# Zero rows under the short operands of attention and recurrence products

**Profile.** How to read it: one execution, slowest core, us unless ns; L and a number is a source line. 1 busy time by engine, 2 the same in 40 slices (tenths; PEclk the granted TensorE clock), 3 DMA queues, 4 the chain that set the end, 5 groups by cost and what they waited for, 6 DMA issues and landing times.

```text
span 4753.7 us, 37085 instructions
## 1 busy us (share of the span) xinstructions
PE 3800.1 (80%) x11412; PEld 2164.3 (46%) x11412; DVE 3131.9 (66%) x6068; ACT 771.7 (16%) x1320; POOL 1789.2 (38%) x1567
## 2 busy tenths in 40 slices
PE   7767877796588896876986967689988999999980
PEld 2434644454363454543553535544444444444440
DVE  1132112211688558796666989978888888888897
ACT  1041001101230122112222214410000000010100
POOL 0000000000466335665211322246666666666564
PEclk9865786798799555987556977789999999999995
DMA  6101220233899657998435766689999999999997
GB/s 253 67 18 60 87 75 28 71 103 142 298 363 349 211 189 242 349 403 320 145 114 168 240 217 199 189 322 409 410 407 401 409 408 399 406 401 409 399 389 260
DMA packets 434554, 1227.28 MB, mean 258 GB/s; under 512 B 39740, under 2 KB 160700, under 8 KB 430276
## 3 DMA queue, kind: packets, MB, share of 16 engines
q0 software_dynamic: 221184, 805.40, 45.1%
q1 hardware_dynamic: 106176, 209.81, 12.5%
q10 hardware_dynamic: 107024, 210.04, 11.9%
HBM read 1158.71 MB, written 66.39 MB: 258 GB/s over the span
## 4 chain that ended last, share of the span: by engine, by line
PE 20%; DMA 18%; DVE 17%; POOL 9%; issue 8%; ACT 2%; SPq 0%; DVEq 0%; POOLq 0%; ACTq 0%
DMA expert_rows<-in_expert_u,expert_index 12%; POOL expert_rows L2760 9%; PE ps_all L2171 5%; PE ps_all L1793 3%; PE ps_all L1796 2%; DVE acc L2977 2%; PE ps_all L1830 2%; DMA expert_rows<-in_expert_v,expert_index 2%; PE ps_all L1594 2%; DVE keep L2443 2%; DVE expert_rows L2961 2%; PE ps_all L2470 1%; PE ps_all L2194 1%; PE ps_all L1822 1%; DVE half_index L2850 1%
## 5 line engine op out<-in xcount | busy, mean ns | idle before, releaser
L2760 POOL DMA_INDIRECT expert_rows<-in_expert_v,expert_index x768 | 891.6, 1161 | 1020.0 <-DVE acc L2977 430.8
L2760 POOL DMA_INDIRECT expert_rows<-in_expert_u,expert_index x768 | 887.4, 1155 | 724.8 <-DVE acc L2977 318.8
L2961 DVE CUSTOM_DVE_ANT_0 expert_rows<-expert_rows,h_rows_sb 128x1024 f32<-128x1024 f32 x768 | 923.5, 1224 | 167.5 <-DMA expert_rows<-in_expert_u,expert_index 157.3
L2977 DVE SCALAR_TENSOR_TENSOR acc<-expert_rows,weights,acc 128x1024 f32<-128x1024 f32 x756 | 937.6, 1290 | 25.0 <-DMA expert_rows<-in_expert_v,expert_index 22.1
L2490 PE MATMUL ps_all<-branchT,side 128*128 128x512 f32 x1536 | 720.1, 620 | 96.8 <-DVE side L2455 93.0
L2481 PE MATMUL ps_all<-hT,branchT 128*128 128x384 f32 x2048 | 703.8, 498 | 59.6 <-ACT side L2425 45.4
L2481 PEld LDWEIGHTS ps_all<-hT,branchT 128*128 128x128 f32 x2048 | 398.3, 195 | 373.5 <-issue 144.2
L2490 PEld LDWEIGHTS ps_all<-branchT,side 128*128 128x128 f32 x1536 | 302.2, 199 | 472.6 <-issue 331.7
L2171 PE MATMUL ps_all<-hT,side 128*128 128x384 f32 x1152 | 399.2, 505 | 48.2 <-ACT hT L2252 20.9
L2171 PEld LDWEIGHTS ps_all<-hT,side 128*128 128x128 f32 x1152 | 225.8, 198 | 210.0 <-issue 27.8
L2470 PE MATMUL ps_all<-keep 128*128 128x128 f32 x768 | 143.9, 354 | 73.3 <-DVE keep L2443 46.8
(11 more groups left out here) (401 smaller groups left out, 4659.9 us busy)
## 6 DMA issues: line engine op xcount, KB each, us to landing
branchT<-in_expert_uT ACTq DMA_DIRECT2D x128, 512.0 KB, 7.2
branchT<-in_expert_vj ACTq DMA_DIRECT2D x128, 512.0 KB, 9.6
w_mod_ring<-in_w_mod SPq DMA_DIRECT2D x12, 2048.0 KB, 9.8
gate_rows<-branchT ACTq DMA_DIRECT2D x12, 2048.0 KB, 9.8
keep<-gate_rows ACTq DMA_DIRECT2D x32, 768.0 KB, 11.9
side<-in_w_blk SPq DMA_DIRECT2D x40, 512.0 KB, 6.2
expert_rows<-in_expert_u,expert_index POOLq DMA_INDIRECT x768, 13.0
expert_rows<-in_expert_v,expert_index POOLq DMA_INDIRECT x768, 11.1
```

The costliest lines, as they stand in the source:

```text
L2760: pool.indirect_dma_start(rows[:, r % ROWS, :], None, io[table], bass.IndirectOffsetOnAxis(ap=eidx[:, q % 3, k:k + 1], axis=0)).then_inc(r ...
L2961: dve.tensor_tensor_reduce(rows[:, r % ROWS, :], rows[:, r % ROWS, :], h2[:, :], 1.0, 0.0, ALU.mult, ALU.add, dot[:, j, k:k + 1]).then_inc ...
L2977: dve.scalar_tensor_tensor(own, rows[:, r % ROWS, :], wgt[:, j, k:k + 1], own, ALU.mult, ALU.add).then_inc(row_used, 1)
```

**Timings so far.**

- profiled execution: 4755.63 us (span of the instructions 4753.7)
- runs: 4762.98, 4752.75, 4748.34 us
- TensorE busy: 3800.1 us, 80% of the span
- VectorE busy: 3131.9 us, 66%
- GpSimd busy: 1789.2 us, 38%
- ScalarE busy: 771.7 us, 16%
- granted TensorE clock, mean: 0.813 of full speed
- DMA: 1227.28 MB, mean 258 GB/s

**Computes.**

```python
def fox_attend(q, F_q, q_pos, k, v, F_k):          # 8 heads x 64
    s = einsum('blhd,bshd->bhls', q, k) * 64 ** -0.5
    s = s + F_q[..., None] - F_k[:, :, None, :]      # F: running sum of log forget gates
    p = softmax(where(causal, s, -1e30))
    return einsum('bhls,bshd->blhd', p, v)

def mlstm_chunk(carry, inp):                         # 4 heads x 128, chunk by chunk
    dmat = where(causal, bcum[:, None] - bcum[None] + it[None], -1e30)
    m = maximum(dmat.max(-1), m0 + bcum)
    w, a = exp(dmat - m), exp(m0 + bcum - m)
    ws = w * (q @ k.T)
    h = (ws @ v + a * (q @ C0)) / maximum(abs(ws.sum(-1) + a * (q @ n0)), exp(-m))
    ...                                              # new C, n, m

def peer(x, ...):                                    # 8 heads, 16 of 16384 experts each
    g = softmax(best 16 product-key scores)
    return sum(g * gelu(expert_u[idx] @ x) * expert_v[idx])

def trunk_layer(x, ...):
    ha, hb = token_mix(...)                          # fox and mlstm beside each other
    merged = sigmoid(ga) * (ha @ w_pa) + sigmoid(gb) * (hb @ w_pb)
    x = x + gt1 * (merged @ w_o)
    return x + gt2 * peer(norm(x))
```

**Change tried.** Every product of attention and recurrence named above gets 128 rows. `negF` and `rows` become 128 rows high and are cleared once by a new phase on VectorE; the selectors take all 128 rows of `head_rows`. The queries of a pair are kept twice, once for each head, with zeros in the other head's 64 rows, and are multiplied with all 128 rows of the keys. In the first attention VectorE clears and copies; in later attention SyncE loads each 64-row part by a DMA of its own and VectorE clears the other parts once for each chunk, in a new beat "blank". The streams' selector products (L763, L766) stay as they are.

```diff
+def phase_blank(nc, spans):
+    ...
+        @block.vector
+        def _(dve):
+            for span in spans:
+                dve.memset(span, 0.0).then_inc(done, 1)
+            dve.wait_ge(done, len(spans))
@@ phase_attend_prompt
-        qp = m.sb("q_pair", [P, SEQ])
+        qp = m.sb("q_pair", [P, 2, SEQ])
-        sel = m.sb("sel_pair", [AH, 2, P])
+        sel = m.sb("sel_pair", [P, 2, P])
-                pool.tensor_copy(sel[:, :, :], head_rows[0:AH, bass.ds(p * 2, 2), :]).then_inc(staged_sel, 1)
+                pool.tensor_copy(sel[:, :, :], head_rows[:, bass.ds(p * 2, 2), :]).then_inc(staged_sel, 1)
-                        pe.matmul(ps_s[:, u % 2, lo:lo + n], qp[rows, t * P:(t + 1) * P], kp[rows, lo:lo + n],
+                        pe.matmul(ps_s[:, u % 2, lo:lo + n], qp[:, hh, t * P:(t + 1) * P], kp[:, lo:lo + n],
-                pe.wait_ge(staged_qk, p * 2 + 2)
+                pe.wait_ge(staged_qk, p * 3 + 5)
+            for hh in range(2):
+                dve.memset(qp[(1 - hh) * AD:(2 - hh) * AD, hh, :], 0.0).then_inc(staged_qk, 1)
...
-                dve.tensor_copy(qp[:, :], blk(0)).then_inc(staged_qk, 1)
+                for hh in range(2):
+                    own = slice(hh * AD, (hh + 1) * AD)
+                    dve.tensor_copy(qp[own, hh, :], qk[own, bass.ds(p, 1), 0:SEQ].rearrange("p o t -> p (o t)")).then_inc(staged_qk, 1)
@@ phase_mlstm
-        sel = m.sb("sel_head", [BH, P])
+        sel = m.sb("sel_head", [P, P])
-                pool.tensor_copy(sel[:, :], head(head_rows[0:BH], h)).then_inc(staged, 1)
+                pool.tensor_copy(sel[:, :], head(head_rows, h)).then_inc(staged, 1)
@@ class Later
-        sp.dma_start(q[:, 0, :], self.q_rows[:, p, lo:lo + 2 * P]).then_inc(loaded, 16)
-        if self.NL > 2:
-            sp.dma_start(q[:, 1, 0:P], self.q_rows[:, p, lo + 2 * P:lo + 3 * P]).then_inc(loaded, 16)
+        for hh in range(2):
+            own = slice(hh * AD, (hh + 1) * AD)
+            for i in range(self.NL):
+                sp.dma_start(self.slot(q, hh, i)[own], self.q_rows[own, p, lo + i * P:lo + (i + 1) * P]).then_inc(loaded, 16)
...
+    def slot(self, q, hh, i):
+        n = hh * self.NL + i
+        return q[:, n // 2, n % 2 * P:(n % 2 + 1) * P]
+    def vector_blank(self, dve):
+        for q, _, _ in self.pair:
+            for hh in range(2):
+                other = slice((1 - hh) * AD, (2 - hh) * AD)
+                for i in range(self.NL):
+                    dve.memset(self.slot(q, hh, i)[other], 0.0).then_inc(self.s.blanked, 1)
...
+            if b == 0:
+                pe.wait_ge(self.s.blanked, self.past["blanked"] + 4 * self.NL)
-                queries = q[half, i // 2, i % 2 * P:(i % 2 + 1) * P]
-                pe.matmul(out[:, lo:lo + n], self.head_rows[0:AH, 2 * p + hh, :], self.negF[:, lo:lo + n], start=True, stop=False)
+                queries = self.slot(q, hh, i)
+                pe.matmul(out[:, lo:lo + n], self.head_rows[:, 2 * p + hh, :], self.negF[:, lo:lo + n], start=True, stop=False)
...
-                    pe.matmul(out[:, lo + whole:lo + n], queries, k[half, (lo + whole) // 256, 0:n - whole], start=False, stop=not last)
+                    pe.matmul(out[:, lo + whole:lo + n], queries, k[:, (lo + whole) // 256, 0:n - whole], start=False, stop=not last)
-            sel = self.head_rows[0:BH, h, :]
+            sel = self.head_rows[:, h, :]
@@ side_beats
+        beats.append((("blank", c), 0, 0, 2, 1))
@@ phase_experts, VectorE's beats
+                    if kind == "blank":
+                        if c == 0:
+                            dve.wait_ge(project.blk_psum, Project.BLOCKS)
+                            for j in range(2):
+                                dve.wait_ge(project.row_stored[j], (Project.ROWS + 1 - j) // 2 * 16)
+                        else:
+                            dve.wait_ge(rest[0].s.main_psum, Rest.SCORE)
+                        L.vector_blank(dve)
+                        yield
@@ build
-        negF = keep[0:AH, 1536:1536 + SEQ]
-        rows = keep[0:BH, 2560:2560 + 2 * T].rearrange("p (n t) -> p n t", n=2)
+        negF = keep[:, 1536:1536 + SEQ]
+        rows = keep[:, 2560:2560 + 2 * T].rearrange("p (n t) -> p n t", n=2)
+        phase_blank(nc, (keep[:, 1536:4864],))
```

More of the change, by code:

```diff
@@ L106, in _ @@
             sp.wait_ge(loaded, 16)
+def phase_blank(nc, spans):
+    with ExitStack() as ctx:
+        done = Mem(nc, ctx).sem("blanked")
+        block = ctx.enter_context(nc.Block())
+        @block.vector
[3 more added lines that the diff above has]
+            dve.wait_ge(done, len(spans))
 def phase_modulation(nc, io, modT, A1, A2, hT, ident, ones):
@@ L542, in _ @@
                     dve.wait_ge(lf_ready, 1)
-                    s.did(dve.tensor_tensor_scan(negF[:, :], one[:, :], lf[0:AH, 0:SEQ], 0.0, ALU.mult, ALU.subtract))
+                    s.did(dve.tensor_tensor_scan(negF[0:AH, :], one[:, :], lf[0:AH, 0:SEQ], 0.0, ALU.mult, ALU.subtract))
             s.settle()
@@ L619, in scores @@
                         pe.wait_ge(exp_done, p * U + u - 1)
-                    rows = slice(hh * AD, (hh + 1) * AD)
                     for lo in range(0, (t + 1) * P, 512):
@@ L890, in _ @@
             s.did(dve.scalar_tensor_tensor(neg_m[:, :], b[:, :], -1.0, M[:, :], ALU.mult, ALU.subtract))
-            s.did(dve.tensor_scalar(rows[:, 0, :], M[:, :], -1.0, None, ALU.mult))
+            s.did(dve.tensor_scalar(rows[0:BH, 0, :], M[:, :], -1.0, None, ALU.mult))
             s.did(dve.tensor_tensor(chunks(u_end), chunks(u), chunks(M)[:, :, P - 1:P].to_broadcast([BH, NPT, P]), ALU.subtract))
@@ L898, in _ @@
             s.settle()
-            s.did(dve.tensor_tensor(chunks(rows[:, 1, :]), m0p[:, :].unsqueeze(2).to_broadcast([BH, NPT, P]), chunks(M), ALU.subtract))
-            s.did(dve.tensor_tensor(streams(rows[:, 1, :]), m0s[:, :].unsqueeze(2).to_broadcast([BH, NB, LS]), streams(M), ALU.subtract))
+            s.did(dve.tensor_tensor(chunks(rows[0:BH, 1, :]), m0p[:, :].unsqueeze(2).to_broadcast([BH, NPT, P]), chunks(M), ALU.subtract))
+            s.did(dve.tensor_tensor(streams(rows[0:BH, 1, :]), m0s[:, :].unsqueeze(2).to_broadcast([BH, NB, LS]), streams(M), ALU.subtract))
             s.settle()
@@ L1656, in __init__ @@
         self.pair_loaded, self.head_loaded = m.sems("l_pair_loaded", 2), m.sems("l_head_loaded", 2)
-        self.ghb_loaded, self.c_stored = m.sem("l_ghb_loaded"), m.sem("l_c_stored")
+        self.ghb_loaded, self.c_stored, self.blanked = m.sem("l_ghb_loaded"), m.sem("l_c_stored"), m.sem("l_blanked")
         one = lambda *names: (m.sem("l_" + n) for n in names)
@@ L1713 @@
     COUNTED = BY_BEAT + BY_BATCH + BY_TILE + BY_HEAD
-    ONCE = ("tail", "pair_loaded", "head_loaded", "ghb_loaded", "c_stored")
+    ONCE = ("blanked", "tail", "pair_loaded", "head_loaded", "ghb_loaded", "c_stored")
     def totals(self):
@@ L1721, in totals @@
         counts.update({name: BH for name in self.BY_HEAD})
-        counts.update(tail=self.TAIL * BH, pair_loaded=2 * self.pair_parts(), head_loaded=2 * 64, ghb_loaded=16)
+        counts.update(blanked=4 * self.NL, tail=self.TAIL * BH, pair_loaded=2 * self.pair_parts(), head_loaded=2 * 64, ghb_loaded=16)
         return counts
@@ L1754, in pair_parts @@
     def pair_parts(self):
-        return 16 * (4 if self.NL > 2 else 3)
+        return 16 * (2 * self.NL + 2)
+    def slot(self, q, hh, i):
[7 more added lines that the diff above has]
+                    dve.memset(self.slot(q, hh, i)[other], 0.0).then_inc(self.s.blanked, 1)
     def sync_head(self, sp, h):
@@ L1786, in scores @@
                 pe.wait_ge(self.s.exp_done, self.past["exp_done"] + b - 1)
-            half = slice(hh * AD, (hh + 1) * AD)
             out = ps[:, 2 * (b % 2):2 * (b % 2) + 2, :].rearrange("p b t -> p (b t)")
@@ L1791, in scores @@
                 last = lo + n == (t + 1) * P
-                queries = q[half, i // 2, i % 2 * P:(i % 2 + 1) * P]
-                pe.matmul(out[:, lo:lo + n], self.head_rows[0:AH, 2 * p + hh, :], self.negF[:, lo:lo + n], start=True, stop=False)
+                queries = self.slot(q, hh, i)
+                pe.matmul(out[:, lo:lo + n], self.head_rows[:, 2 * p + hh, :], self.negF[:, lo:lo + n], start=True, stop=False)
                 whole = n // 256 * 256
                 if whole:
-                    pe.matmul(out[:, lo:lo + whole].rearrange("p (n t) -> p n t", t=256), queries, k[half, lo // 256:(lo + whole) // 256, :],
+                    pe.matmul(out[:, lo:lo + whole].rearrange("p (n t) -> p n t", t=256), queries, k[:, lo // 256:(lo + whole) // 256, :],
                               start=False, stop=whole == n and not last)
                 if whole < n:
-                    pe.matmul(out[:, lo + whole:lo + n], queries, k[half, (lo + whole) // 256, 0:n - whole], start=False, stop=not last)
+                    pe.matmul(out[:, lo + whole:lo + n], queries, k[:, (lo + whole) // 256, 0:n - whole], start=False, stop=not last)
```

**Forecast.** TensorE, at its low clock, was taken to bound later attention. Terms -76 - 58 - 30 - 16 - 3 + 9 = -174 us from 4755.6 gave 4582, less 2.9 for the median, rounded 4580 us; range 4540 to 4665.

**After the run.** New time over old: 0.9602, so faster.

The changed kernel takes 4563.77 us (median of four runs, 4558.68 to 4577.09) against 4754.14 before: a ratio of 0.9602, with a 95% interval of 0.9576 to 0.9628. The forecast was 4580, the range 4540 to 4665. The profiled execution took 4577.09 (span 4575.2), 13 above its median, so stages are compared span against span: 4753.7 - 4575.2 = 178.5, where my sum said 174.

What follows compares the result with a forecast made beforehand.

Steps and rivals of the forecast that it cites:

- The mechanism: Attention and recurrence: few-row products keep TensorE's clock at its lower level, 1.2 of 2.4 GHz; zero-padding to 128 rows raises it.
- Rival A: Whole kernel: the clock stays low and only product spacing improves, -66 us, 4687 us; chance 0.09.
- rival C: Score products: padded ones lose a weight-load overlap, +41 us with the additions, 4794 us; chance 0.03.
- Rival B: Whole kernel: the clock flickers as VectorE's selections starve TensorE, -120 us, 4633 us; chance 0.18.
- my signs: Later attention's chunks, if right: clock 0.8 or more, VectorE over 80% busy, row max waits some 30 us a chunk.
- First chunk: Later attention, 24 beats, 243.4 us: VectorE's 136.2 us plus waits ends last at 167, -76 us (bounds -107 and 0).
- the wait of 1.3 us a beat: Both later-attention chunks: VectorE's remaining wait for scores per beat, taken as 1.3 us between 0 and 4.8.
- Second chunk: Later attention, 16 beats, 212.9 us: VectorE's 134.4 us plus waits gives 155, -58 us (bounds -79 and 0).
- First attention: 24 units, 135.4 us: TensorE's products save 52, partly lost to the ScalarE and VectorE chain, -30 us (bounds -12 and -52).
- First recurrence: 16 steps, 134.7 us: each step's scores fall by 1.1 to 1.7 us, -16 us (bounds -8 and -28).
- Later recurrence: 20 steps, 118.7 us: VectorE's work covers TensorE, so only -3 us (bounds 0 and -22).
- What is added: New clearing phase +3.7 us, first attention's clears and copies +2.1, later loads and odd rest; together +9 (bounds +5 and +24).

Runs made afterwards that it cites:

- Experiment 1: Changed kernel with both score products of prompt and later attention back at one height of 64 rows, recurrences still padded: 4722.4 us, ratio 0.9937.
- experiment 7: Kernel before the change, with only ScalarE's order changed so that selections' exponentials come after the next attention beats: 4759.4 us, ratio 1.0008.
- Experiments 5 and 6: Changed kernel, first with 1 to 9 idle products in TensorE's later-attention waits: 4553.6 us; then instead with selections' exponentials later in ScalarE's order: 4544.0 us.
- experiment 11: Changed kernel plus streams' selectors at 128 rows, clearing on GpSimd, dense selections' exponential later on ScalarE, idle products in seven TensorE waits: 4517.4 us.
- experiment 8: Changed kernel with the selectors of both recurrences back at 4 rows, attention keeping 128 rows: 4591.9 us, ratio 0.9656.
- experiments 1 to 3: Changed kernel with both score products at 64 rows: 4722.4 us; only queries back to 64 rows: 4681.2; only selectors back to 8 rows: 4713.5.
- experiment 9: Changed kernel with the streams' selector products also at 128 rows and the clearing moved to GpSimd beside the first projection: 4540.7 us, ratio 0.9551.

**Why the prediction was right, and where its steps were not.**

**The mechanism** held. The lower clock was the price of the few-row products, and zeros padded in do not prevent the higher one. Experiment 1 separates this from spacing: both score products at one height of 64 rows, clock 0.50 to 0.53, and 25 us left of the 178 that the three attention stretches had gained. Rival A (clock low, 4687) and rival C (slower) fell with the profile after; experiment 1 also shows that A's price was too kind: closer spacing gave 25 us in three stretches where I had put 58. Rival B's time (4633) was missed too, but what it described is there in the second chunk, where the clock is 0.78 and falls in the gap shown above. Three of my signs failed in that chunk: a clock of 0.8 or more, VectorE over 80% busy (132.9 of 176.8 us, 75%), and waits of some 30 us (58.6 with the one at the start). In the first chunk all three were met (0.91, 91%, 15.9 us).

The Trainium skill, "TensorE: Matmul & The Clock Gate", section "What's actually happening", ties the clock to how busy the array has recently been. Taken as busy time this does not agree with the runs, 93% busy at 0.50 against 79% at 0.91; its other half, that idle time brings the low level back, agrees with the 3 us stretches above (1.00 ahead of the gap of 8.62 us, 0.50 behind it).

**First chunk**, -76 against -100: the term that failed is the wait of 1.3 us a beat. The waits after the start are 5.2/24 = 0.2; all of VectorE's idle time in the stretch, which 136.2 + 24 x 1.3 had to cover, is 13.7/24 = 0.6, and 4.2 of it lies ahead of the first row max. VectorE's own work fell from 136.2 to 130.6.

**Second chunk**, -58 against -35: the same 1.3, mis-sized the other way. The waits after the start are 31.6/16 = 2.0, and all of VectorE's idle time 43.9/16 = 2.7; 5.9 of it lies ahead of the first row max, for which the sum had no term of its own. I wrote that "long selections on VectorE will let the clock drop now and then; the 1.3 holds that". The drop is real, but I took it for the whole price, and nothing in this term looks at ScalarE, where the selections hold the next exponential. One line of the waits of before, in this stretch, had it:

```profile
ACT dense_gates L2782 <- DVE dense_neg_best L2862: 45.4, 6, 8.4
```

TensorE covered that then (experiment 7). Experiments 5 and 6 each take out part of the 31.6 (14 and 18 us) and overlap: experiment 11, which has both in part, still has 37.8 - 27.1 = 10.7, where their sum would have left nothing. My two chunk terms came to -134 and the chunks to -135: two errors that cancelled, not a good estimate. The rest cancelled likewise: first attention and recurrence gave 21 us more than my terms, the start and everything else lost 18 more, so the total (-178.5 against -174) is closer than its parts.

**First attention**, -30 against -43. TensorE's busy time fell by 48.2, near the 52 I worked out; its idle time rose from 32.0 to 36.8 between these marks. For the chain through ScalarE and VectorE I had held back 22; TensorE's idle time rose by 5.

**First recurrence**, -16 against -23: mis-sized, inside its bounds, confirmed as its own by experiment 8. **Later recurrence**, -3: between these marks +2.2 in the first, but 4.8 and 1.6 us of gain by experiment 8, so the term was fair.

**What is added.** The clearing took 2.83 us, and the issue of the constants behind it came 5.41 later than before, 1.35 of which was there ahead of it:

```profile
149.74 2.83 DVE L118 MEMSET keep<- 128x3328 f32 x1 [7.02 <-PEq L268]
```

So 4.1 where I had 3.7. The 0.6 in it for a phase's entry stood on no row; beside the clearing itself the phase took about 1.2. The two clears of first attention's queries took 0.9 in front of it. SyncE's six issues took 3.84 us, 0.64 each and not 0.43:

```profile
1492.36 3.84 SPq L1766 DMA_DIRECT2D branchT<-q_rows  x6
```

and TensorE's wait in front of the first chunk grew only from 24.9 to 26.4.

**Given back** was little. The new beat shifts VectorE's plan in the last stages: its instructions in the last stage ahead of the dense experts (233.6 us before) went from 240 to 292, and the two stages ahead of it lost 27 and 26. The three together, from the last recurrence on, grew by 3.1 us. The same 292 stand in experiments 1 to 3, whose clock is low, and 240 in experiment 7, which has no such beat, so it is the plan's doing and not the clock's. The dense stage took 1535.5 against 1532.3 us, as forecast. The last stage ahead of it, before and after (VectorE stands third, behind PE and PEld):

```profile
2886.54:3120.15 233.61, 146.07 (x777) 130.80 (x778) 212.09 (x240) 106.26 (x104) 50.97 (x32) 0.75 0.63 186
...
2681.22:2935.05 253.83, 152.93 (x778) 136.09 (x778) 231.08 (x292) 106.15 (x104) 62.90 (x40) 0.69 0.63 189
```

**What to carry to other kernels.**

Where a stretch of matmuls is nearly always busy and its granted clock is still at the low level, look at the rows of the operands, and pad all products of the loop: padding one of two gave between nearly half of the gain and nothing here. Before pricing what remains when a bound goes, read the waits of every engine in that stretch, not only of the two that stand in the chain: here a queue that had been covered, ScalarE's, came next. An idle product in a wait is worth its length only if it ends before the wait does.

**What the runs showed of the hardware that was not expected.**

- How much clock one padded product brings differs by stretch: with one of the two score products padded, first attention stays at 0.50 and 0.51, with both it is at 0.83; in the first chunk it goes 0.50, then 0.64 or 0.66, then 0.91.
- Unequal heights cost time at either level, about 0.10 us a record at the high and 0.14 at the low one. With padded queries only, at the high level (granted 0.99 between 2202 and 2206), and the changed kernel below it:

```profile
2203.45 1.12 PE L1824 MATMUL ps_all<-keep 8*128 8x512 f32 x2
2204.51 1.12 PE L1827 MATMUL ps_all<-branchT 128*128 128x512 f32 x2
...
2137.52 1.02 PE L1824 MATMUL ps_all<-keep 128*128 128x512 f32 x2
2138.38 1.02 PE L1827 MATMUL ps_all<-hT 128*128 128x512 f32 x2
```

  1.06 us from pair to pair, 0.53 a record, where two products of 128 rows take 0.43 (2138.38 after 2137.52). At the low level it was 1.00 against 0.86. The Trainium skill, "TensorE: Matmul & The Clock Gate", section "The mechanism", has a weight load overlap a running matmul only where the row groups differ. Here neighbours of one full height are the closest, so the runs do not bear it out.
- Two padded score products per stream (experiment 9) took 21 to 25 of 156 to 160 us from a stretch in which most products already had 128 rows.
